# Statistics, silu and tile splits placed elsewhere around the norms of a two-layer hybrid backbone

## Chip, cores and metric

The kernel runs on one core of a Trainium2 chip, in one launch. The metric is the device time of an execution in microseconds. Engines are called PE (TensorE), DVE (VectorE), ACT (ScalarE), POOL (GpSimd) and SP (SyncE, which issues the DMAs).

## The reference, cut to what matters

Two layers work on 512 latent tokens and 256 context tokens, 1024 wide. A layer is a half-step SwiGLU, a token mixing (differential attention, a convolution and a Fourier part), and a second half-step SwiGLU. Each of these starts with an RMS norm that a shift and a scale modulate. Layer 1 needs no context output, so its second SwiGLU runs on latent tokens alone.

```python
def rmsnorm(x, g):
    y = xf * rsqrt(mean(xf * xf, axis=-1) + EPS)
    return y * g
def ffn_sublayer(s, m, i, g, wg, wu, wd):
    h = rmsnorm(s, g) * (1 + m[3*i+1]) + m[3*i]
    return s + 0.5 * m[3*i+2] * ((silu(h @ wg) * (h @ wu)) @ wd)
def hybrid_layer(x, ctx, ...):
    x, ctx = ffn_sublayer(x, ...), ffn_sublayer(ctx, ...)      # D_FF = 2816
    ... u = h @ w_in; attention, convolution, Fourier; y = concat @ w_out
    x = x + mx[5] * y                                          # ctx too in layer 0
    ctx = ffn_sublayer(ctx, ...)  (layer 0 only);  x = ffn_sublayer(x, ...)
```

## The kernel before

**Data.** Activations stand transposed, `xT` with 8 chunks `k` of 128 features by 768 tokens. Every fp32 product is made of three matmuls (`mm3`, lines L1171 to L1173): high by high, low by high and high by low part. So each operand is split into a high part (an ACT copy, `w_hi` or `h_hi`) and a low part (a DVE subtraction, `w_lo` or `h_lo`).

**Program order.** Every engine has its own program, written out by hand, and semaphores between them. PE works strictly in its order. Results go to 8 PSUM banks that are handed out in turn by a planner (`Plan.slot`): before a slot's first matmul PE waits (`wait_bank`) until the engine that read the bank's previous slot has freed it. Weights arrive through two raw buffers (SP issues the load when DVE's split has released a buffer) and stand, split, in a ring of 12 chunks.

**The four FFNs** are f = 0 to 3 (two per layer). An FFN has 11 groups of 256 hidden columns. Group 0 is made in `gate_up_first`: tokens are taken as a first tile (the context, 256 columns) and a second tile (the latent tokens, 512 columns), because the norm of the first is ready sooner. For f = 3 both tiles are 256 latent tokens. In the first tile PE makes a pass over the 8 chunks for the gate (both column halves c) and a second one for up; in the second tile it makes one pass for each c with gate and up together. Within these passes PE also makes `stat` for the second tile (L1194: a product with ones that sums the squares over the partitions), at the place that `STAT_AT` names.

For f in `FAST` (0, 1, 2) groups 2 to 10 use seven products of half-size blocks, `PRODUCTS` (1, 6, 5, 7, 2, 3, 4), in place of eight. Products 2, 3 and 4 accumulate into the banks of 1, 5 and 7, so PE has to wait until these were copied out: 1 and 5 by ACT (`gate_taken`, `up_taken`, L1801), 7 by DVE (`corner`). The routine `pair(x)` holds the order of two such groups and of the down projections of two earlier ones, for each engine.

**The end of an FFN.** The last group's up products give the hidden values of the right token half (`right_slots`) and of the left one (`left_slots`). PE then makes the last down projection, for the context tile first. DVE adds each result to `xT` (`add_one`, L2369), ACT squares it (L1732), POOL sums the squares over the chunks (`sqsum`, L1163). PE's `stat` sums over partitions, ACT takes the root (L1740), DVE the reciprocal (L2224, `over_rms`), then per chunk DVE scales (`tn`, L2234), ACT makes `h_hi` (L1748) and DVE `h_lo` (L2245). PE waits for each chunk's `h_lo`. Between these, ACT and DVE split the next stage's first tiles (`nxt[0]`, `nxt[1]`). After f = 0 and 2 the token mixing starts with `keys_first`, which has a `stat` of its own for the second tile.

**Silu** of group 0 is ACT's `std_silu` (L1855; `hidden`, L1782, for f = 3); it frees the gate's bank. DVE's `std_prod` (L2540) multiplies with the up result and frees that bank.

## Time and profile before

| what | value |
|---|---|
| median of 3 runs | 2739.49 us (2739.39 to 2739.58) |
| profiled execution, its own time | 2733.11 us |
| its span, first to last instruction | 2731.3 us |
| PE busy in it | 2606.2 us (95%) |
| DVE busy | 1973.8 us (72%) |
| ACT busy | 958.2 us (35%) |
| mean granted TensorE clock | 0.987 |

The profiled execution lies 6.4 us under the median, and its span 1.8 us under its own time. Positions in the text are us from the span's start. In it the stages lie so: f = 0 from about 50 to 592, mixing to 968, f = 1 to 1505, f = 2 to 2047, mixing to 2330, f = 3 to 2710.

### The profile page before, as it was taken

How to read it: one execution, taken by the hardware profiler on the slowest of the kernel's cores; microseconds unless marked ns; L12 is line 12 of the kernel's file. 1: busy time of each engine (PE TensorE's matmuls, PEld its weight loads, DVE VectorE, ACT ScalarE, POOL GpSimd, SP SyncE). 2: the span in 40 equal slices, each digit the busy share in tenths (PEclk: the TensorE clock that was granted, in tenths of full speed). 3: DMA queues.
4: the chain of work that ended last, by engine and by line, in shares of the span. 5: the costliest groups of instructions: out<-in, count | busy, mean ns of one | idle time of the engine just before them, and what ended most of it. 6: DMA issues, size and time to landing. Idle time of an engine off the chain costs nothing. (4 is left out here: it accounts for less than half of the span.)

```text
span 2731.3 us, 40276 instructions
## 1 busy us (share of the span) xinstructions
PE 2606.2 (95%) x14704; PEld 2355.3 (86%) x14704; DVE 1973.8 (72%) x3138; ACT 958.2 (35%) x1674; POOL 167.3 (6%) x316
## 2 busy tenths in 40 slices
PE   6999999989997999999999999999999988999998
PEld 4899999988955889999999799999987856888886
DVE  5688888888847278888888787777768665544445
ACT  4333432332157242432332424333423264322222
POOL 2000000020003200000001000000010013100001
PEclk8999999999999999999999999999999999999999
DMA  8134333322111113333333133334313111222221
GB/s 300 43 120 132 118 92 121 111 90 95 63 46 33 32 54 101 120 95 117 108 123 111 44 105 116 105 108 126 116 43 100 62 62 32 78 92 92 92 94 61
DMA packets 190672, 256.21 MB, mean 94 GB/s; under 512 B 7262, under 2 KB 130764, under 8 KB 190540
## 3 DMA queue, kind: packets, MB, share of 16 engines
q1 hardware_dynamic: 190540, 254.43, 29.2%
q8 instruction: 85, 1.39, 0.2%
q14 instruction: 47, 0.39, 0.0%
HBM read 252.31 MB, written 2.10 MB: 93 GB/s over the span
## 5 line engine op out<-in xcount | busy, mean ns | idle before, releaser
L1171 PE MATMUL ps<-h_hi,w_hi 128*128 128x384 f32 (+2 forms) x2440 | 844.5, 346 | 33.2 <-DVE h_lo L2245 17.8
L1173 PE MATMUL ps<-h_hi,w_lo 128*128 128x384 f32 (+2 forms) x2440 | 837.0, 343 | 0.0
L1172 PE MATMUL ps<-h_lo,w_hi 128*128 128x384 f32 (+2 forms) x2328 | 800.9, 344 | 0.0
L1171 PEld LDWEIGHTS ps<-h_hi,w_hi 128*128 128x128 f32 x2440 | 462.8, 190 | 82.6 <-issue 24.1
L1173 PEld LDWEIGHTS ps<-h_hi,w_lo 128*128 128x128 f32 x2440 | 462.9, 190 | 31.7
L1172 PEld LDWEIGHTS ps<-h_lo,w_hi 128*128 128x128 f32 x2328 | 441.6, 190 | 29.6 <-issue 1.0
L1723 ACT ACTIVATE w_hi<-raw 128x512 fp32r<-128x512 f32 x348 | 210.1, 626 | 350.7 <-PE ps L1173 272.0
L1171 PE MATMUL ps<-t_hi,w_hi 128*128 128x384 f32 x864 | 292.7, 339 | 0.0
L1173 PE MATMUL ps<-t_hi,w_lo 128*128 128x384 f32 x864 | 292.4, 338 | 0.0
L1172 PE MATMUL ps<-t_lo,w_hi 128*128 128x384 f32 x864 | 292.2, 338 | 0.0
L2300 DVE SCALAR_TENSOR_TENSOR side_acc<-side_raw,ccol,side_acc 128x512 f32<-128x512 f32 x364 | 258.0, 745 | 7.2 <-DMA side_raw<-in_w_ada 7.0
L2412 DVE TENSOR_TENSOR w_lo<-raw,w_hi 128x512 fp32r<-128x512 f32 x348 | 231.0, 683 | 16.5 <-ACT w_hi L1723 16.5
L1163 POOL TENSOR_TENSOR sqsum<-sqsum,sq 128x256 f32<-128x256 f32 (+1 forms) x98 | 99.1, 1014 | 2060.3 <-ACT sq L1732 2053.7
L1171 PE MATMUL ps<-even_hi,w_hi 128*128 128x384 f32 (+2 forms) x576 | 197.6, 343 | 4.8 <-DVE even_lo L2509 4.8
L1173 PE MATMUL ps<-even_hi,w_lo 128*128 128x384 f32 (+2 forms) x576 | 195.3, 339 | 0.0
L1172 PE MATMUL ps<-even_lo,w_hi 128*128 128x384 f32 (+2 forms) x576 | 194.4, 337 | 0.0
L2529 DVE SCALAR_TENSOR_TENSOR xT<-ps,gate,xT 128x384 f32<-128x384 f32 x360 | 151.2, 476 | 53.4 <-PE ps L1173 53.3
L2218 DVE TENSOR_TENSOR w_lo<-raw,w_hi 128x2048 fp32r<-128x2048 f32 x71 | 162.2, 2286 | 31.0 <-ACT w_hi L1712 30.9
L1723 ACT ACTIVATE w_hi<-w_sum 128x512 fp32r<-128x512 f32 x162 | 100.0, 627 | 201.1 <-DVE w_sum L896 107.3
L1712 ACT ACTIVATE w_hi<-raw 128x2048 fp32r<-128x2048 f32 x71 | 134.5, 1908 | 91.2 <-PE ps L1173 90.8
L1171 PEld LDWEIGHTS ps<-t_hi,w_hi 128*128 128x128 f32 x864 | 162.6, 188 | 0.3 <-issue 0.3
L1172 PEld LDWEIGHTS ps<-t_lo,w_hi 128*128 128x128 f32 x864 | 162.6, 188 | 0.0
(213 smaller groups left out, 3663.4 us busy)
## 6 DMA issues: line engine op xcount, KB each, us to landing
side_raw<-in_w_ada SPq DMA_DIRECT2D x240, 256.0 KB, 2.7
raw<-in_w_ffn_gate SPq DMA_DIRECT2D x44, 1024.0 KB, 5.3
raw<-in_w_ffn_up SPq DMA_DIRECT2D x44, 1024.0 KB, 5.4
raw<-in_w_ffn_down SPq DMA_DIRECT2D x44, 1024.0 KB, 5.1
raw<-in_w_in SPq DMA_DIRECT2D x14, 1024.0 KB, 5.2
ada_buf<-in_w_ada SPq DMA_DIRECT2D x12, 1024.0 KB, 12.7
raw<-in_w_out SPq DMA_DIRECT2D x8, 1024.0 KB, 5.1
raw<-in_w_in SPq DMA_DIRECT2D x8, 512.0 KB, 7.5
```

The lines of the kernel that those rows point to most:

```text
L1163: nc.gpsimd.tensor_tensor(sqsum[:, o:o + n], sqsum[:, o:o + n], sq[:, j % 2, o:o + n], ALU.add)\
L1171: mm(out, wh, xh, start=start, stop=False, skip_group_check=reopened)
L1172: mm(out, wh, xl, start=False, stop=False, skip_group_check=reopened)
L1173: return mm(out, wl, xh, start=False, stop=stop, skip_group_check=reopened)
L1712: act_fn(in_ring(w_hi, k0), raw_of(k0)[:], ACT.Copy).then_inc(w_hi_done, 1)
L1723: act_fn(ring_part(w_hi, key(g)), part_source(key(g)), ACT.Copy).then_inc(w_hi_done, 1)
L2218: tt(in_ring(w_lo, k0), raw_of(k0)[:], in_ring(w_hi, k0).bitcast(F), ALU.subtract).then_inc(w_split, 1)
L2300: ins = stt(out=side_acc[:, v, :], in0=side_raw[k % 2][:], scalar=c, in1=side_acc[:, v, :], op0=ALU.mult, op1=ALU.add)
L2412: tt(ring_part(w_lo, key(g)), part_source(key(g)), ring_part(w_hi, key(g)).bitcast(F), ALU.subtract)\
L2529: ins = stt(out=xT[:, j, o:o + n], in0=ps[:, bank_of(key(x)), at_:at_ + n], scalar=gate[:, f // 2, i, j, v:v + 1], in1=xT[:, j, o:o + n], ...
```

## The change

It reorders work on PE, ACT and DVE around the norms; no instruction is added or left out. In words:

- `STAT_AT`: the second tile's statistics move to chunk 5 of the gate pass for f = 1, to chunk 5 of the (now joint) pass for f = 2, and to the head of the up pass for f = 3.
- Last down projection of f = 0, 1, 2: the next norm's statistics move from behind chunk 1 to behind chunk 2 of the second tile. In `keys_first` they move from ahead of chunk 3 to ahead of chunk 4.
- `LAST_PRODUCTS`: the last group's up product 3 is made ahead of product 2, and DVE's `first_block` (which needs product 2) moves behind the right half.
- For f = 2 the first tile's gate and up passes become one pass over the chunks.
- Silu and product of the first tile are taken for both column halves ahead of the split of tile (G, f, 1).
- In `pair(2)` the splits of the down tile of group 1 move: on ACT all four behind `gate_taken(5)`, on DVE all four behind `corner`.

```diff
@@ -83,11 +83,12 @@
 MIX_SIDE = (0, NG - 1)
-STAT_AT = (None, 1, 1, 1)
+STAT_AT = (None, ("g", 5), ("gu", 5), ("u", 0))
 FAST = (0, 1, 2)
...
 PRODUCTS = (1, 6, 5, 7, 2, 3, 4)
+LAST_PRODUCTS = (1, 6, 5, 7, 3, 2, 4)
 SUM_OF = {5: 0, 6: 1, 3: 2}
@@ -284,7 +285,7 @@
         banks = {}
-        for n, p in enumerate(PRODUCTS):
+        for n, p in enumerate(LAST_PRODUCTS if (w, g) == ("U", NG - 1) else PRODUCTS):
             key = (w + "p", f, g, p)
@@ -311,7 +312,8 @@
-        if f and key == ("u", f, 0, 0, last_slots(f)[0]):
+        w = STAT_AT[f] and STAT_AT[f][0][0]
+        if f and key == (w, f, 0, 0, last_slots(f)[0]):
             q = (0, 2, 3, 5)[f]
@@ -322,7 +324,10 @@
         first, second = last_slots(f)
-        for key in [(w, f, 0, c, first) for w in "gu" for c in range(2)] + [(w, f, 0, c, second) for c in range(2) for w in "gu"]:
+        passes = [(w, f, 0, c, first) for w in "gu" for c in range(2)]
+        if f == 2:
+            passes = [(w, f, 0, c, first) for c in range(2) for w in "gu"]
+        for key in passes + [(w, f, 0, c, second) for c in range(2) for w in "gu"]:
             self.second_stat(f, key)
@@ -354,7 +359,7 @@
                 self.slot(("d", f, NG - 1, j, s))
-                if s == second and j == 1:
+                if s == second and j == 2:
                     self.slot(("stat", after, seg_order(after)[0]))
@@ -1253,7 +1258,7 @@
                         operands[p] = (t_hi[:, n], t_lo[:, n])
-                    for n, p in enumerate(PRODUCTS):
+                    for n, p in enumerate(LAST_PRODUCTS if (w, g) == ("U", NG - 1) else PRODUCTS):
                         wait_split(lambda x: (w, f, x, p), g, it)
@@ -1306,14 +1311,18 @@
                         o, n = PIECES[s][:2]
-                        for ws, cs_ in (("g", (0, 1)), ("u", (0, 1))) if s == first else (("gu", (0,)), ("gu", (1,))):
-                            if s == first and ws == "u":
+                        if s == second:
+                            passes = (("gu", (0,)), ("gu", (1,)))
+                        else:
+                            passes = (("gu", (0, 1)),) if f == 2 else (("g", (0, 1)), ("u", (0, 1)))
+                        for ws, cs_ in passes:
+                            if s == first and "u" in ws:
                                 wait_split(("U", f, 0))
...
                             for k in range(KD):
-                                if k == STAT_AT[f] and s == first and ws == "u":
+                                if (ws, k) == STAT_AT[f] and s == first:
                                     stat(q, second)
@@ -1394,7 +1403,7 @@
                         last.then_inc(products, 1)
-                        if s == second and j == (1 if f in FAST else 3):
+                        if s == second and j == (2 if f in FAST else 3):
                             stat(after, seg_order(after)[0])
@@ -1431,7 +1440,7 @@
                     for k in range(KD):
-                        if s == 1 and k == 3:
+                        if s == 1 and k == 4:
                             stat(q, 0)
@@ -1776,8 +1785,18 @@
                     pieces = sorted(last_slots(f)) if g == 0 else range(len(ss))
+                    if g == 0:
+                        s = last_slots(f)[0]
+                        o, n = PIECES[s][:2]
+                        for c in range(2):
+                            key = ("g", f, 0, c, s)
+                            wait_products(act, key)
+                            act_fn(sil[:, c, o:o + n], pt(key, n), ACT.Silu).then_inc(bank_free[bank_of(key)], 1)
+                        split(("G", f, 1))
                     for c in range(2):
                         for s, (o, n) in [(s, PIECES[s][:2]) for s in pieces]:
+                            if g == 0 and s == last_slots(f)[0]:
+                                continue
                             wait_products(act, lambda x: ("g", f, x, c, s), g, it)
@@ -1844,9 +1863,9 @@
-                def std_silu(g, c):
-
-                    for s in range(2):
+                def std_silu(g, c, ss_=(0, 1)):
+
+                    for s in ss_:
                         o, n = PIECES[s][:2]
@@ -1856,8 +1875,12 @@
+                    first, second = last_slots(f)
                     for c in range(2):
-                        std_silu(0, c)
+                        std_silu(0, c, (first,))
+                    split(("G", f, 1))
+                    for c in range(2):
+                        std_silu(0, c, (second,))
                     split(("U", f, 1))
@@ -1886,9 +1909,13 @@
                     gate_taken(1, x, it)
-                    parts("D", (0, 1), x - 1, it)
-                    gate_taken(5, x, it)
-                    parts("D", (2, 3), x - 1, it)
+                    if x == 2:
+                        gate_taken(5, x, it)
+                        parts("D", range(4), x - 1, it)
+                    else:
+                        parts("D", (0, 1), x - 1, it)
+                        gate_taken(5, x, it)
+                        parts("D", (2, 3), x - 1, it)
                     gate_corner(x, it)
@@ -1927,7 +1954,6 @@
                 if f in FAST:
-                    split(("G", f, 1))
                     first_hidden()
@@ -1943,7 +1969,6 @@
                     rounds[0] = LOOPS
-                    split(("G", f, 1))
                     hidden(0)
@@ -2530,9 +2555,9 @@
-                def std_prod(g, c):
-
-                    for s in range(2):
+                def std_prod(g, c, ss_=(0, 1)):
+
+                    for s in ss_:
                         o, n = PIECES[s][:2]
@@ -2551,10 +2576,11 @@
                         hid_low(x - 1, it)
-                    low("D", (0, 1), q, it)
+                    if x > 2:
+                        low("D", (0, 1), q, it)
                     side(p, (1,), it)
                     corner("G", x, it)
-                    low("D", (2, 3), q, it)
+                    low("D", (2, 3) if x > 2 else range(4), q, it)
                     weight_sum("U", x, (1, 2), it)
@@ -2612,10 +2638,10 @@
                         split(nxt[0])
-                        first_block(x)
                         right_slots(x)
...
                         hid_low_half(x, 1)
+                        first_block(x)
                         left_slots(x)
@@ -2661,10 +2687,13 @@
                 if f in FAST:
+                    first, second = last_slots(f)
+                    std_prod(0, 0, (first,))
+                    std_prod(0, 1, (first,))
                     split(("G", f, 1))
                     token_sums()
-                    std_prod(0, 0)
-                    std_prod(0, 1)
+                    std_prod(0, 0, (second,))
+                    std_prod(0, 1, (second,))
                     split(("U", f, 1))
```

## Rows read from the trace of the kernel before

**Rows 1.** The page's first part: busy time of each engine.

```profile
PE 2606.2 (95%) x14704; PEld 2355.3 (86%) x14704; DVE 1973.8 (72%) x3138; ACT 958.2 (35%) x1674; POOL 167.3 (6%) x316
```

**Rows 2.** Who PE waited for: us in total, times, longest.

```profile
PE ps L1171 <- DVE h_lo L2245: 17.8, 15, 3.1
...
PE ps L1194 <- POOL sqsum L1163: 12.8, 6, 5.7
...
PE ps L1171 <- ACT sil L1801: 7.4, 3, 2.8
...
PE ps L1171 <- DVE even_lo L2509: 4.8, 3, 1.7
...
PE ps L1171 <- issue: 4.5, 3, 2.3
...
PE ps L1171 <- ACT sil L1855: 0.7, 2, 0.4
```

**Rows 3.** Timeline, group 2 of f = 1 (start, length, instruction, idle before).

```profile
1051.88 1.15 ACT L1723 ACTIVATE w_hi<-raw 128x512 fp32r<-128x512 f32 x2 [4.44 <-DMA raw<-in_w_ffn_down]
...
1053.54 0.41 PE L1171 MATMUL ps<-h_hi,w_hi 128*128 128x384 f32 x1 [2.83 <-ACT sil L1801]
```

**Rows 4.** Timeline, group 0 of f = 1: POOL, PE and ACT.

```profile
969.94 2.60 POOL L1163 TENSOR_TENSOR sqsum<-sqsum,sq 128x512 f32<-128x512 f32 x1 [4.13 <-ACT sq L1732]
...
974.71 1.02 PE L1194 MATMUL ps<-sqsum,ones 128*128 128x512 f32 x2
...
982.32 0.47 PE L1171 MATMUL ps<-h_hi,w_hi 128*128 128x512 f32 x1 [1.56 <-DVE h_lo L2245]
...
994.10 0.87 ACT L1855 ACTIVATE sil<-ps 128x512 f32<-128x512 f32 x2
```

**Rows 5.** Busy time by stretch; PEclk is the third number from the end.

```profile
968.24:974.71 6.47, 6.47 (x55) 6.47 (x54) 2.95 (x2) 0.63 (x1) 2.60 (x1) 1.00 0.28 91
982.32:993.96 11.64, 11.64 (x48) 8.44 (x48) 10.28 (x14) 7.31 (x8) 0.00 (x0) 1.00 0.00 0
995.07:1006.23 11.16, 11.16 (x48) 8.90 (x48) 7.50 (x5) 0.64 (x2) 0.00 (x0) 1.00 0.42 141
...
1596.48:1602.49 6.01, 6.01 (x25) 6.01 (x26) 5.82 (x11) 2.97 (x7) 0.00 (x0) 0.72 0.58 164
...
2361.58:2369.07 7.49, 7.49 (x48) 7.27 (x48) 1.61 (x4) 0.95 (x3) 0.00 (x0) 0.77 0.40 142
```

**Rows 6.** Timeline, end of f = 0: DVE, PE and ACT.

```profile
569.16 0.56 DVE L2434 TENSOR_TENSOR prod<-ps,prod 128x384 f32<-128x384 f32 x1 [0.49 <-PE ps L1173]
...
583.16 0.67 PE L1194 MATMUL ps<-sqsum,ones 128*128 128x256 f32 x2 [1.64 <-POOL sqsum L1163]
...
585.95 0.47 ACT L1740 ACTIVATE std<-ps,epsc 128x256 f32<-128x256 f32 x1
```

**Rows 7.** Timeline, keys at the head of the first mixing: PE and ACT.

```profile
600.00 1.10 PE L1194 MATMUL ps<-sqsum,ones 128*128 128x512 f32 x2 [1.07 <-POOL sqsum L1163]
...
602.42 0.67 ACT L1740 ACTIVATE std<-ps,epsc 128x512 f32<-128x512 f32 x1
```

**Rows 8.** Timeline, group 0 of f = 2: DVE and PE.

```profile
1503.95 1.50 DVE L2245 SCALAR_TENSOR_TENSOR h_lo<-tn,mod,h_hi 128x256 fp32r<-128x256 f32 x1
...
1512.74 0.47 DVE L2245 SCALAR_TENSOR_TENSOR h_lo<-tn,mod,h_hi 128x256 fp32r<-128x256 f32 x1
...
1518.17 1.02 PE L1194 MATMUL ps<-sqsum,ones 128*128 128x512 f32 x2
...
1525.78 0.47 PE L1171 MATMUL ps<-h_hi,w_hi 128*128 128x512 f32 x1 [1.57 <-DVE h_lo L2245]
```

**Rows 9.** Timeline, group 0 of f = 3: POOL and PE.

```profile
2345.04 2.25 POOL L1163 TENSOR_TENSOR sqsum<-sqsum,sq 128x256 f32<-128x256 f32 x1 [3.19 <-ACT sq L1732]
...
2346.76 0.39 PE L1171 MATMUL ps<-h_hi,w_hi 128*128 128x256 f32 x1 [1.57 <-DVE w_lo L2218]
...
2361.58 0.36 PE L1171 MATMUL ps<-h_hi,w_hi 128*128 128x256 f32 x1 [2.28 <-issue]
```

## The prediction

> **What bounds the kernel now.** I began with the page's busy times [rows 1]: PE is busy for 95% of the span, DVE for 72%. So an edit is worth what it takes from PE's idle 125 us, or costs what it adds there. The list of who PE waited for [rows 2] says where that time lies. The reader is to see five kinds at the norms and heads of FFNs: 17.8 us on `h_lo` (the norm's last step), 12.8 us on POOL's sums of squares, of which 5.7 is one wait at the kernel's end that the diff leaves alone, so 7.1 on five others; 7.4 us on ACT's copy of a product (three times, once in each of f = 0, 1, 2), 4.8 us on the last group's low part (three times), 4.5 us called "issue" (three times) and 0.7 on silu (twice). The other idle time is in attention and the start. Then I read the timeline around each norm [rows 3, 4, 6 to 9], to see what would be late next, and the pace of PE by stretch [rows 5].
>
> **The change part by part.** Sums are made on the profiled execution, 2733.1 us (span 2731.3), which lies 6.4 us under the median of 2739.5; I subtract the same gain from both. The change only reorders, so no instruction has a price; waits have.
>
> *Group 2's third product, f = 0, 1, 2.* Product 3 goes into product 5's bank, which ACT must copy out first. In ACT's order the splits of two down parts stand ahead of that copy, and ACT sits idle for 4.44 us until their weights land; PE waits 2.83 us for the copy [rows 3]. With the copy ahead, nothing between it and the end of product 5 is outstanding: product 5 is two products of PE older than the wait. All three waits go, 7.4 us [rows 2]. What is late next would be product 4, which needs DVE's `corner`; DVE too loses its wait for the late down parts ahead of `corner`, so it keeps step. The down parts themselves land when they did, and are first needed behind eight down products. Gain 7.4; bounds 0, if DVE's later work gives it back, and 7.4.
>
> *First tile's silu.* In the second tile the last slot (up, second column half) has the bank of the first gate slot. ACT frees that bank after the high parts of the norm, a split of 2048 columns and silu of another tile, two silus that end at 994.97 [rows 4]: that is the "issue" wait, 4.5 us in three [rows 2]. The 0.7 us are the next slot's bank, the second column half's silu. The new order frees both before the split, whose inputs are older than the pass, and with the statistics' slot ahead of the gates (f = 1, 2) the last slot gets the statistics' bank. Behind the moved split wait DVE's low part, then SP's load into the freed raw buffer; ACT reaches the split after two 256-column silus, and the tile is needed only after the whole second pass of 11.16 us [rows 5]. So no price there. Gain 1.1 and 0.37 each for f = 1 and 2, 2.28 for f = 3 [rows 9]. For f = 3 the 0.4 us that would be saved behind it goes to the next tile's split, which still hangs on the pass's end: I count nothing.
>
> *f = 1, statistics in the gate pass.* The pass starts at 968.24 and runs 54 matmuls in 6.47 us, 0.12 each [rows 5]. Chunk 5 comes after 30, at 971.8. POOL's last sum ends at 972.54 [rows 4], so PE now waits 0.9 us, with the rest of both passes behind it; POOL is not sped up. The statistics (1.02) run at 972.7 in place of 974.7, so `h_lo` of the second tile comes 2.0 earlier, at 980.3. The other 66 matmuls take 7.9, so PE is through at 981.6 and goes on at once: 0.7 better than 982.32. The next pass, held to 11.64 by the norm's pace, can run in 11.16 [rows 5]: 0.5. Gain here 1.2, with the silu part 2.7. Bounds: 0 of the 1.2, if the sum comes later, and 1.6, if PE needn't wait.
>
> *Last group's products.* DVE is idle for 0.49 us until product 3 is there [rows 6]; made first, it is there when DVE comes. PE's restart comes that 0.49 and the 0.55 of `first_block` earlier. But the sums of squares start behind the left half, which now has `first_block` ahead of it: only about 0.5 of the 1.0 reaches the norm. f = 0 and 1: 0.5 each. f = 2 has no side work between and I see no idle time of DVE there: 0. Bounds: 0, and the whole 4.8.
>
> *Statistics behind chunk 2, and ahead of chunk 4 in the keys.* They look like 7.1 us. But the statistics that ran at 583.16 after a wait of 1.64 end at 583.83, and ACT takes the root only at 585.95, after a split, two squares and a table load [rows 6]. Later DVE scales, held by its own queue. So PE does one more chunk while it would have waited, arrives earlier at the keys, and waits there for `h_lo` instead. The same in the keys: statistics end at 601.1, the root starts at 602.42 behind the high parts [rows 7], and it wouldn't start sooner. I take 0; bounds 0 and 7.1. The reason is in DVE's rows: one `h_lo` of 256 columns takes 0.47 us, another 1.50 while POOL adds [rows 8].
> The Trainium skill (page "SBUF — State Buffer", section "Who interferes with whom") says that a DVE instruction with two SBUF inputs and a GpSimd instruction that reads SBUF exclude each other, the later one blocking in full. The trace agrees, with that 0.47 against 1.50. By that rule the norm's pace belongs to DVE and POOL, and these edits are worth 0; without it one would book the 7.1.
>
> *f = 2, one joint pass.* Before, gate and up passes followed one another and the statistics came at 1518.17, in the up pass. Now each chunk has 12 matmuls, 1.4 us at 0.12, and chunks come at that pace or slower, so PE follows `h_lo`. Chunk 4's is ready at 1513.21 [rows 8], with the 0.5 of the part above 1512.7; its matmuls end at 1514.2, and the statistics follow. POOL's sum is done before. ACT has made its last high part by about then, so the chain from statistics to restart keeps its 1525.78 - 1518.17 = 7.61: restart at 1521.8, a gain of 4.0, of which 0.5 is the part above. PE is through with the first tile at 1514.2 + 1.0 + 36 x 0.12 = 1519.5, so the norm decides. The up weights are needed 5 to 6 us sooner; their split stands ahead of the reciprocal in DVE's order, so it costs nothing. With the silu part 1.1 + 0.4: 5.5. Bounds 2, if the clock falls in the pass, and 6.
>
> *f = 3, statistics at the head of the up pass.* PE gets there at 2346.76, the sum is done at 2347.29 [rows 9]: PE waits some 0.65 us with the whole pass behind it, and the second tile's chunks aren't what it lacks. So 2.28 - 0.65 = 1.6.
>
> *Clock.* Two of the waits that go were followed by stretches at the lower level (1.2 GHz in place of 2.4): granted clock 0.72 over 6.01 us behind f = 2's copy wait, 0.77 over 7.49 us behind f = 3's silu wait [rows 5]. Lost there: 0.28 x 6.01 + 0.23 x 7.49 = 3.4 us, which should come back. Against it, PE now waits in fewer, longer pieces, by the sums above: 1.6 (the statistics' wait) on top of what it waits already ahead of each keys pass and of f = 2, 1.1 more in the middle of the keys, 2.3 in f = 2 (1521.8 - 1519.5), 0.65 on top of 1.57 in f = 3; I estimate some 2 us each. Each of these seven may bring a stretch such as that of 7.49, which cost 1.7. Ahead of a wait for `h_lo` it costs nothing, as at three of the seven; I take one of the rest, -2.
>
> Sum: 7.4 + 2.7 + 0.5 + 5.5 + 1.6 = 17.7, clock +1.4: **19 us**. The profiled execution would take 2714, the median 2720.5.
>
> **Rivals.**
> 1. *The statistics' waits are gained too* (the norm follows PE). For it: they are waits of PE like the others. Against it: the 2.1 us between statistics and root [rows 6]. 17.7 + 3.4 + 7.1 = 28: 2711.
> 2. *Gains are given back.* f = 0 to 2 are loops in which DVE has 72% [rows 1]; PE that starts 2 us earlier could meet DVE's splits later, so that the 7.4 comes back as waits on `w_lo`, or four of the longer waits each bring a slow stretch. Against it: in the loops PE waits nowhere now. 19 - 7.4 = 11.6, with two more slow stretches 8: 2728 to 2731.
> 3. *Slower: the clock.* PE's longer idle pieces drop it at all seven places, each for twice the stretch seen, 3.4 us each, 24 us, against 17.7 without any recovery: 2746. It decides from seven such places on; four leave it faster. For it: the 0.77 behind an idle time of 2.28 [rows 5, 9]. Against it: the passes right behind the waits of 1.56 and 1.10 us in f = 1 have 1.00 [rows 5].
> The Trainium skill (page "TensorE: Matmul & The Clock Gate", section "What's actually happening") says that the gate has only these two levels, and sets them by how busy PE has recently been. By that rule longer waits in one piece are worse than the same time in small ones; the trace shows it only in part, as said.
> 4. *It doesn't do what it says:* silu isn't what frees the bank, the 5.2 us of "issue" and silu stay. 19 - 5 = 14: 2725.5.
>
> **How the numbers follow.** The forecast, with rival 4 in it, 2715 to 2726: 0.64. Rival 1: 0.08. Rival 2: 0.18. No change to be measured: 0.07. Rival 3 and anything slower: 0.03. A difference under 0.2% (5.5 us) can't be told from none here. Range: 2713 to 2730.5; it leaves out rival 1, the last two and the tail of rival 2. Faster 0.90, same 0.07, slower 0.03.
>
> **What would show it.** In the changed profile: no wait of PE on L1801's copy at the three places; no "issue" waits behind the first pass of the second tile; f = 2's group 0 shorter by 5, f = 1's by 2 to 3; waits on the sums of squares much smaller, and those on `h_lo` larger by about as much; a new wait of 0.9 at f = 1's and of 0.65 at f = 3's statistics. I am wrong if `h_lo` waits don't grow (rival 1), if waits on `w_lo` turn up in the loops (rival 2), or if the granted clock's mean falls under the 0.987 of before (rival 3).

## The result, and the profile after

The kernel after takes 2717.32 us (median of 4 runs, 2712.58 to 2719.33), the one before 2739.44 us in the runs beside it: a ratio of 0.992, with a 95% interval of 0.9905 to 0.9934. It is faster by 22 us; 2720.5 was forecast, 2713 to 2730.5 the range. The profiled execution fell from 2733.11 to 2712.58 us, by 20.5; each lies under the median of its kernel, by 6.4 and 4.7 us.

Line numbers are those of the kernel after (`mm3` L1176 to L1178, statistics L1199, DVE's scaling L2259 and `h_lo` L2270). First, who PE waited for (us in total, times, longest), the answer to [rows 2]:

```profile
PE ps L1176 <- DVE h_lo L2270: 22.0, 13, 2.8
...
PE ps L1199 <- POOL sqsum L1168: 11.0, 6, 5.7
...
PE ps L1176 <- DVE even_lo L2534: 2.2, 3, 1.3
...
PE ps L1176 <- DVE w_lo L2243: 0.4, 1, 0.4
```

Three kinds of wait have left the list: ACT's copy of a product (7.4), the "issue" waits behind the second tile's first pass (4.5), silu (0.7, and another 0.4 in f = 3). Waits for the last group's low part fell from 4.8 to 2.2. Of the waits at the norms the one that grew is that for `h_lo`, by 4.2. At the five places that the prediction adds up to 7.1 the waits on the sum are now 2.4; two new ones, 0.68 in f = 1 and 2.24 in f = 3, come on top.

The end of f = 0 and the keys, PE and ACT on the timeline (start, length, instruction, idle before), to be held against [rows 6, 7]:

```profile
570.85 0.39 PE L1176 MATMUL ps<-even_hi,w_hi 128*128 128x256 f32 x1 [0.48 <-DVE even_lo L2534]
...
581.78 0.67 PE L1199 MATMUL ps<-sqsum,ones 128*128 128x256 f32 x2 [0.78 <-POOL sqsum L1168]
...
584.55 0.48 ACT L1749 ACTIVATE std<-ps,epsc 128x256 f32<-128x256 f32 x1
...
591.50 0.35 PE L1176 MATMUL ps<-h_hi,w_hi 128*128 128x256 f32 x1 [2.07 <-DVE h_lo L2270]
...
607.55 0.47 PE L1176 MATMUL ps<-h_hi,w_hi 128*128 128x512 f32 x1 [1.99 <-DVE h_lo L2270]
```

The reader is to see the trade: the waits on the sum fell from 1.64 and 1.07 to 0.78 and none, and the waits for `h_lo` in the same stretch grew from 0.72, 1.22 and 0.68 to 2.07, 1.22 and 1.99. The root still starts 2.1 us behind the end of the statistics.

Group 0 of f = 1 and f = 2, for [rows 3, 4, 8]; group 2's two copies run back to back:

```profile
966.64 2.59 POOL L1168 TENSOR_TENSOR sqsum<-sqsum,sq 128x512 f32<-128x512 f32 x1 [4.14 <-ACT sq L1741]
...
969.38 0.67 PE L1199 MATMUL ps<-sqsum,ones 128*128 128x512 f32 x1 [0.68 <-POOL sqsum L1168]
...
978.22 0.40 PE L1176 MATMUL ps<-h_hi,w_hi 128*128 128x512 f32 x1
...
987.03 0.66 ACT L1874 ACTIVATE sil<-ps 128x256 f32<-128x256 f32 x2
987.57 1.92 ACT L1721 ACTIVATE w_hi<-raw 128x2048 fp32r<-128x2048 f32 x1
...
1040.26 0.84 ACT L1820 ACTIVATE sil<-ps 128x384 f32<-128x384 f32 x2
...
1504.29 0.59 PE L1199 MATMUL ps<-sqsum,ones 128*128 128x512 f32 x1
...
1511.90 0.77 PE L1176 MATMUL ps<-h_hi,w_hi 128*128 128x512 f32 x1 [2.29 <-DVE h_lo L2270]
```

The two silus stand ahead of the split of 1.92, and in f = 1 PE enters the second tile's pass (978.22) without a wait. In f = 2 the statistics come without a wait, and 7.61 us later PE restarts: just the distance that [rows 8] show for the kernel before. Head of f = 3 (DVE, PE), for [rows 9]:

```profile
2326.89 2.28 DVE L2243 TENSOR_TENSOR w_lo<-raw,w_hi 128x2048 fp32r<-128x2048 f32 x1
...
2329.90 0.46 PE L1199 MATMUL ps<-sqsum,ones 128*128 128x256 f32 x1 [2.24 <-POOL sqsum L1168]
```

Four stretches for the clock (PEclk is the third number from the end), for [rows 5]:

```profile
1511.90:1524.00 12.10, 12.10 (x47) 9.90 (x48) 10.21 (x18) 7.77 (x10) 0.00 (x0) 0.87 0.00 0
1577.00:1584.00 7.00, 7.00 (x42) 7.00 (x41) 6.81 (x13) 3.62 (x7) 0.00 (x0) 1.00 1.00 350
2329.90:2338.00 8.10, 8.10 (x53) 8.05 (x54) 6.53 (x12) 3.15 (x7) 0.00 (x0) 0.79 0.41 129
2346.00:2354.00 8.00, 8.00 (x50) 7.16 (x50) 4.25 (x8) 4.75 (x5) 0.00 (x0) 1.00 0.39 132
```

Where the clock was low before (behind f = 2's copy, behind f = 3's first pass) it is 1.00 now, and it is under 1 behind the two longest new waits, 2.29 and 2.24 us (the second is not all POOL's: see stat_late3).

### The profile page after: what moved, and what is told of

It is laid out like the page before. It is cut to its first block and busy times, and to the rows that moved or that the text cites. A ratio compares the mean times of both kernels' runs of the same rounds, so it can differ in the third digit from the quotient of the medians.

```text
span 2710.8 us, 40273 instructions
## 1 busy us (share of the span) xinstructions
PE 2597.9 (96%) x14704; PEld 2353.0 (87%) x14704; DVE 1972.6 (73%) x3138; ACT 958.3 (35%) x1674; POOL 167.5 (6%) x316
## 3 DMA queue, kind: packets, MB, share of 16 engines
q8 instruction: 85, 1.39, 0.2%
## 5 line engine op out<-in xcount | busy, mean ns | idle before, releaser
L1176 PE MATMUL ps<-h_hi,w_hi 128*128 128x384 f32 (+2 forms) x2440 | 842.1, 345 | 23.3 <-DVE h_lo L2270 22.0
L1178 PE MATMUL ps<-h_hi,w_lo 128*128 128x384 f32 (+2 forms) x2440 | 836.0, 343 | 0.0
L1176 PEld LDWEIGHTS ps<-h_hi,w_hi 128*128 128x128 f32 x2440 | 462.1, 189 | 67.2 <-issue 22.5
L1178 PEld LDWEIGHTS ps<-h_hi,w_lo 128*128 128x128 f32 x2440 | 462.0, 189 | 31.8
L1176 PE MATMUL ps<-t_hi,w_hi 128*128 128x384 f32 x864 | 292.1, 338 | 0.0
L1178 PE MATMUL ps<-t_hi,w_lo 128*128 128x384 f32 x864 | 292.0, 338 | 0.0
L1176 PE MATMUL ps<-even_hi,w_hi 128*128 128x384 f32 (+2 forms) x576 | 197.6, 343 | 2.2 <-DVE even_lo L2534 2.2
L1178 PE MATMUL ps<-even_hi,w_lo 128*128 128x384 f32 (+2 forms) x576 | 195.2, 339 | 0.0
L1176 PEld LDWEIGHTS ps<-t_hi,w_hi 128*128 128x128 f32 x864 | 162.2, 188 | 0.0
## 6 DMA issues: line engine op xcount, KB each, us to landing
ada_buf<-in_w_ada SPq DMA_DIRECT2D x12, 1024.0 KB, 12.6
```

What stands on the lines that cost most here:

```text
L1176: mm(out, wh, xh, start=start, stop=False, skip_group_check=reopened)
L1178: return mm(out, wl, xh, start=False, stop=stop, skip_group_check=reopened)
```

## The experiments

Two measures are used beside the times. The first is the length of stages, from PE's rows: the start to group 2 of f = 0, from there to the first of the last down products, from there (norm and mixing) to the mixing's end statistics, the head of f = 1 to its group 2, and so on. It shows where a change acted; in stages that a kernel leaves alone it shows the clock of that one execution (up to 1.5 us in an FFN, 1.3 in the norm and head of f = 2, 5 in a mixing). Before in us, the others as differences:

| stage | before | after | pair_order | first_silu | joint_pass | stat_later | last_first |
|---|---|---|---|---|---|---|---|
| start to group 2 of f = 0 | 130.03 | +1.83 | +1.53 | +1.19 | +0.87 | +0.63 | +0.07 |
| f = 0, to last down | 442.66 | -3.67 | -2.63 | +0.05 | -0.07 | +0.09 | -0.96 |
| norm and mixing 0 | 378.68 | -1.46 | +0.16 | +0.26 | +0.32 | +0.20 | -1.34 |
| head of f = 1 | 90.76 | -3.41 | -0.03 | -2.00 | -0.04 | -0.02 | 0.00 |
| f = 1, to last down | 443.25 | -4.26 | -3.22 | +1.08 | +1.13 | +1.44 | +0.53 |
| norm and head of f = 2 | 100.18 | -3.97 | +1.33 | -2.84 | -5.34 | -0.77 | +1.17 |
| f = 2, to last down | 441.90 | -4.62 | -4.16 | +0.01 | -1.46 | +0.06 | -1.99 |
| norm and mixing 1 | 301.84 | +2.03 | +4.95 | 0.00 | +3.97 | +2.48 | +5.22 |
| f = 3 to the end | 402.04 | -3.03 | -2.32 | -3.60 | -1.65 | +0.10 | -2.28 |
| span | 2731.34 | -20.56 | -4.39 | -5.85 | -2.27 | +4.21 | +0.42 |

The second is the length of a norm, from the first of the last down products to the first product of the second tile. Behind f = 0 it is 36.26 to 36.28 us in the kernel before and in the four experiments of the table that leave the last group alone, so a few tenths count there. Behind f = 1, where the clock falls within the norm, it differs by up to 1.3 us in kernels that leave that norm alone:

| kernel | behind f = 0 | f = 1 | f = 2 |
|---|---|---|---|
| before | 36.26 | 40.40 | 36.25 |
| stat_later | 36.27 | 39.62 | 36.25 |
| last_first | 36.72 | 41.58 | 36.74 |
| joint_pass | 36.28 | 37.08 | 36.26 |
| after | 36.70 | 37.49 | 36.71 |
| stat_j5 | 38.69 | 39.59 | 37.86 |
| pool_short | 30.82 | 32.26 | 30.74 |
| pool_second | 32.34 | 33.67 | 32.34 |
| early_split | 36.53 | 37.47 | 37.22 |
| split_behind_adds | 36.56 | 37.36 | 36.61 |
| last_square_pe | 36.39 | 37.75 | 36.28 |

**pair_order**: the kernel before with the copy moved.

```diff
 def pair(x, it=None):                     # ACT
     gate_taken(1, x, it)
-    parts("D", (0, 1), x - 1, it)
-    gate_taken(5, x, it)
-    parts("D", (2, 3), x - 1, it)
+    if x == 2:
+        gate_taken(5, x, it)
+        parts("D", range(4), x - 1, it)
+    else: ...                             # as before; DVE's low parts likewise
```

> The kernel before with one part of the change: in group 2 ACT copies product 5 ahead of the splits of two down parts, and DVE makes its low parts of them later. Theory (the prediction's first term): PE's three waits on that copy, 7.4 us in the kernel before, are gone and come back nowhere; with the stretch at the lower clock behind f = 2's wait (1.7 us) the time falls by 7 to 9 us, to about 2731. Rival (given back): PE's earlier start in the loop returns as waits on DVE's splits or on the last groups' low parts, and the time falls by less than 2 us. In the profile the theory wants no idle time of PE over 0.2 us in group 2 of f = 0, 1, 2, and the three waits ahead of the last down products at their old 1.5 to 1.7 us.

Measured: 2728.05 against 2737.9 us, 0.9963 (0.9949 to 0.9976), -9.9 us. The waits are gone and nothing came back: the three stages lost 2.63, 3.22 and 4.16 us, the waits for the low part stay at 4.8. In f = 2 about 1.7 is clock. The theory holds and the rival falls; the fall is somewhat more than the 7 to 9 us expected, though these lie within its interval.

**first_silu**: the kernel before with the first tile's silus and products ahead of the split.

```diff
 def first_hidden():                       # ACT; DVE's std_prod likewise
+    for c in range(2): std_silu(0, c, (first,))
+    split(("G", f, 1))
-    for c in range(2): std_silu(0, c)
+    for c in range(2): std_silu(0, c, (second,))
```

> The kernel before with one part of the change: the first tile's silus and products of group 0 stand ahead of the next gate split, on ACT and DVE. Theory: the bank of the last slot of the second tile comes free before PE asks for it, so the three waits behind the first pass of the second tile (1.10, 1.07, 2.28) and the two of 0.37 and 0.38 behind them go, 4.8 to 5.2 us, and 1.7 more where the clock fell behind f = 3's; the time falls by 4 to 7 us. Rival (rival 4 of the prediction): something else holds that bank, the waits stay, and the time falls by less than 1 us. Second rival: the split, made later, is late for the next tile, and a wait on it of about 1 us in each FFN takes the place.

Measured: 2731.72 us, 0.9977 (0.9966 to 0.9987), -6.2 us. In f = 1 and 2 both waits are gone; in f = 3 of the 2.28 there is 0.20 left and a wait of 0.48 on the next tile's split has taken the place of silu's 0.39. Silu was what held the bank; rival 4 of the prediction falls. This kernel leaves f = 3's statistics where they were, and its waits in that group are 2.53 us, against 2.90 in the kernel after: by these two traces, moving them to the head of the up pass costs 0.4 us of waits there and gains nothing.

**joint_pass**: the kernel before with f = 2's joint first pass alone.

```diff
-STAT_AT = (None, 1, 1, 1)
+STAT_AT = (None, ("u", 1), ("gu", 5), ("u", 1))
+passes = (("gu", (0, 1)),) if f == 2 else (("g", (0, 1)), ("u", (0, 1)))
```

> The kernel before with one part of the change: in f = 2 the first tile's gate and up run in one pass over the chunks, with the second tile's statistics ahead of chunk 5 of that pass. Theory by the trace of the kernel after: there the statistics came 2.9 us earlier than in the kernel before, counted from the start of the last down products of f = 1, and the wait for the second tile's first chunk grew to 2.29 us; so the time falls by 2 to 3 us, and by some 1.5 more if the stretch at the lower clock in f = 2's pass is shorter. The prediction had 3.5 for this part. Rival: most of the fall in the kernel after comes from the other parts, and this one gives under 1 us.

Measured: 2730.94 us, 0.9979 (0.9970 to 0.9988), -7.0 us. The norm behind f = 1 is 3.3 us shorter; the stage lost 5.34, of which 2.0 lie behind the restart, where the "issue" and silu waits are gone here too (the statistics' new slot frees the bank, so first_silu and this one both count them). So this part alone is worth more than the 2 to 3 us that I expected of it from the kernel after, and about what the prediction gave it (3.5).

Part of this may be clock. In the kernel before the granted clock is 0.50 in a stretch inside this norm:

```profile
1509.19:1516.02 6.83, 5.86 (x25) 5.47 (x26) 6.23 (x11) 2.55 (x5) 1.66 (x2) 0.50 0.00 0
```

From the first tile's first product to the statistics the five traces with two passes have 11.73 to 13.88 us, and the clock fell in that stretch in all five. joint_pass, the kernel after, stat_late3 and split_behind_adds have 9.22 or 9.23, though the clock fell there in the last two. One pass is 2.5 to 4.7 us shorter in these traces; what two passes would take at the full clock none shows.

**stat_later**: the kernel before with the statistics of the first tile behind chunk 2, and of the second ahead of chunk 4.

```diff
-if s == second and j == (1 if f in FAST else 3):
+if s == second and j == (2 if f in FAST else 3):
     stat(after, seg_order(after)[0])
-if s == 1 and k == 3:
+if s == 1 and k == 4:
     stat(q, 0)
```

> The kernel before with one part of the change: the statistics of a norm's first tile run behind chunk 2 of the last down products in place of chunk 1, and those of the second tile ahead of chunk 4 of the keys in place of chunk 3. Theory (the prediction's zero): the norm's own chain (root, reciprocal, scaling) does not start sooner, so the five waits on the sums of squares, 7.1 us, shrink and those on the norm's last step grow by as much; the time moves by less than 2 us either way. Rival 1 of the prediction: the waits are gained, and the time falls by 5 to 7 us.

Measured: 2735.91 us, 0.9994 (0.9985 to 1.0003): no difference that can be told. PE's waits in all:

```profile
PE ps L1171 <- DVE h_lo L2245: 24.6, 14, 5.0
...
PE ps L1194 <- POOL sqsum L1163: 6.6, 4, 5.7
```

PE on the timeline behind f = 0:

```profile
583.92 0.45 PE L1194 MATMUL ps<-sqsum,ones 128*128 128x256 f32 x1 [0.28 <-POOL sqsum L1163]
...
609.68 0.47 PE L1171 MATMUL ps<-h_hi,w_hi 128*128 128x512 f32 x1 [1.78 <-DVE h_lo L2245]
```

The sum's waits fell by 6.2 us and those for `h_lo` grew by 6.8. The norms behind f = 0 and f = 2 have the same length to 0.01 us; that behind f = 1 is 0.8 shorter, as it is in first_silu, which leaves the statistics alone. PE only waits elsewhere.

**last_first**: the kernel before with product 3 ahead of 2 in the last up group, and `first_block` behind the right half.

```diff
-for n, p in enumerate(PRODUCTS):
+for n, p in enumerate(LAST_PRODUCTS if (w, g) == ("U", NG - 1) else PRODUCTS):
...
-first_block(x)
 right_slots(x); side_end(q); hid_low_half(x, 1)
+first_block(x)
 left_slots(x)
```

> The kernel before with one part of the change: the last up group makes product 3 ahead of product 2, and DVE makes its first block behind the right half. Theory of the prediction: PE starts the last down products 1.0 us earlier for f = 0 and 1 (some 0.4 for f = 2), the sums of squares don't follow it, and the time falls by 1 to 1.5 us. In the kernel after, PE's waits there fell by 1.04, 1.04 and 0.46. Rival: the earlier start carries through the norm and all 4.8 us of waits on the low part are gained. Second rival: the norm gives all of it back as waits on its last step, and the time stays.

Measured: 2734.2 us, 0.9993 (0.9984 to 1.0002). PE's waits ahead of the last down products fell from 1.52, 1.52, 1.74 to 0.48, 0.71, 1.27, and the norms behind f = 0 and 2 are 0.46 and 0.49 longer: net 0.6 of 1.04, and nothing for f = 2. That agrees with the prediction's 0.5 for f = 0 and 0 for f = 2, though the time by itself can't tell it from none.

**stat_late3**: the kernel after with later statistics in f = 1 and f = 3.

```diff
-STAT_AT = (None, ("g", 5), ("gu", 5), ("u", 0))
+STAT_AT = (None, ("g", 6), ("gu", 5), ("u", 3))
```

> The kernel after with the second tile's statistics ahead of chunk 6 in place of 5 for f = 1, and ahead of chunk 3 of the up pass in place of chunk 0 for f = 3. In the kernel after PE waits there for POOL's sum, 0.68 and 2.24 us, with work behind it that doesn't need the statistics; a chunk of the pass is 0.72 us. Theory: the waits go, the statistics run when they did, and the second tile's chain keeps step; the time falls by 1.5 to 3, up to 4.5 with the stretch at the lower clock behind the longer wait. Rival: the second tile's chunks are then late for PE, the waits move to the norm's last step, and the time stays.

Measured: 2715.84 us, 0.9921 (0.9907 to 0.9935); the kernel after has 0.992. PE in f = 3:

```profile
2330.63 0.38 PE L1176 MATMUL ps<-h_hi,w_hi 128*128 128x256 f32 x1 [1.57 <-DVE w_lo L2243]
...
2337.51 0.36 PE L1176 MATMUL ps<-h_hi,w_hi 128*128 128x256 f32 x1 [0.44 <-DVE h_lo L2270]
```

The theory is half right. In f = 1 the wait of 0.68 went, and the head is 0.57 shorter. In f = 3 I had read the 2.24 wrongly: 1.57 of it is the up weights' split, which the list hid behind the sum because the sum came last (DVE's split of 2.28 above ends at 2329.17, the statistics start at 2329.90). The statistics themselves cost 0.67, and all of it comes back: 0.44 on `h_lo` and the rest at two later places, so the waits of the group are 2.99 us against 2.90. The time itself can't tell the two kernels apart.

**stat_j5**: the kernel after with the first tile's statistics behind chunk 5.

```diff
-if s == second and j == (2 if f in FAST else 3):
+if s == second and j == (5 if f in FAST else 3):
```

> The kernel after with the first tile's statistics behind chunk 5 of the last down products in place of chunk 2, for f = 0, 1, 2. A chunk is 0.72 us, so PE doesn't wait for POOL's sum (0.78 in the kernel after) and the statistics run some 1.4 us later. Theory (the norm's chain is bound by ACT's split, squares and table load ahead of the root, and by DVE): the root starts some 2 us behind the statistics in the kernel after, so the norm doesn't notice; waits on the sums go, those on the norm's last step grow, the time moves by less than 1.5 us. Rival (the norm follows the statistics): 1.4 us later in each of three norms, 4 us slower.

Measured: 2718.72 us, 0.993 (0.9918 to 0.9942); the norms are longer by 2.0, 2.1 and 1.2 us. My step was wrong: the second tile's down chunks are 512 columns wide, six matmuls of 0.23, so a chunk is 1.4 us, and the statistics came 3.3 later. ACT's root shows what that means:

```profile
584.40 0.48 ACT L1749 ACTIVATE std<-ps,epsc 128x256 f32<-128x256 f32 x1 [1.15 <-PE ps L1199]
...
592.06 0.55 PE L1176 MATMUL ps<-h_hi,w_hi 128*128 128x256 f32 x1 [4.91 <-DVE xT L2394]
```

Counted from the first down product, the root is 1.2 later than in the kernel after, for statistics 3.3 later: the slack between them was 2.1 us, the figure read from [rows 6]. Within it statistics are free; beyond it the root follows. The norm grew by more than the root's 1.2: PE's first key product, the second line, waits here for one of DVE's additions to `xT` and not for `h_lo`. Such an addition is what frees a bank, and moving the statistics' slot also moves which bank the keys get. So the other 0.8 of the 2.0 us need not come from the root; the two were not parted.

**pool_short** and **pool_second**: the kernel after with POOL's sums cut to 16 columns, for both tiles or for the second alone.

```diff
+if s == seg_order(q)[1]:                  # pool_second; pool_short: always
+    n = 16
 nc.gpsimd.tensor_tensor(sqsum[:, o:o + n], sqsum[:, o:o + n], sq[:, j % 2, o:o + n], ALU.add)
```

> The kernel after, in which each of POOL's sums of squares adds 16 columns in place of all (256 or 512), so the norms' statistics lack most of their terms; every wait and signal is kept. Theory (norms are bound by DVE and POOL, which hold each other up): DVE's scaling and low parts of 256 columns, 1.35 to 1.50 us beside POOL's sums in the kernel after, take 0.47 to 0.49; about five such in a norm, 5 us, of which PE sees 2 to 3.5 in each of three norms; PE's waits on the norm's last step fall from 22 to 10 to 14 us and the time by 7 to 13 us. Rival (the norm is bound by ACT and the reciprocal, 1.74 and 3.35 us): only the waits on the sums go, 0.7 to 2.2 us in five places, and the time falls by less than 5 us.

> The kernel after, in which POOL's sums of squares add 16 columns for a norm's second tile alone (those statistics lack most of their terms); the first tile's sums are whole. The run with all sums short gained 20 us in the profiles (2710.8 to 2690.5), and in the norm behind f = 0 the second tile's first product came 5.9 us earlier behind the start of the last down products. Theory (contention): the second tile's sums are not late for anything, the root waits for ACT's high parts, so their whole effect is that DVE's instructions beside them take 1.3 to 1.5 us in place of 0.48; that is 3.5 to 4 of the 5.9 us, and the rest (2 us) is the first tile's sums, which hold up ACT's squares. The norm behind f = 0 then gains 3.3 to 4.2 us, the whole 10 to 15. Rival (lateness of the sums, not contention): the gain comes from the first tile's sums, and this run gains under 1.5 us in that norm, under 5 in all.

Measured: 2692.39 us, 0.9835 (0.9820 to 0.9850), and 2693.95 us, 0.9851 (0.9831 to 0.9871). The norms behind f = 0 are 5.9 and 4.4 us shorter. Most of the gain stays when the first tile's sums are whole: 12.6 of 17.1 us in the three norms of the table, and 18 of 20 us in the spans, which also hold the clock of each execution (0.991 in pool_second's, 0.989 in the others) and PE's last wait on a sum, at the kernel's end (5.7 us in the kernel after, 3.6 in pool_second, 4.0 in pool_short). The same two DVE instructions of the norm behind f = 0, in the kernel after (with the two sums of POOL beside them) and then in pool_second:

```profile
588.37 2.70 POOL L1168 TENSOR_TENSOR sqsum<-sqsum,sq 128x512 f32<-128x512 f32 x2 [1.15 <-ACT sq L1741]
...
588.60 1.35 DVE L2259 SCALAR_TENSOR_TENSOR tn<-xT,amul,rstd 128x256 f32<-128x256 f32 x1
...
589.87 1.48 DVE L2270 SCALAR_TENSOR_TENSOR h_lo<-tn,mod,h_hi 128x256 fp32r<-128x256 f32 x1
```

```profile
588.04 0.48 DVE L2261 SCALAR_TENSOR_TENSOR tn<-xT,amul,rstd 128x256 f32<-128x256 f32 x1
588.43 0.48 DVE L2272 SCALAR_TENSOR_TENSOR h_lo<-tn,mod,h_hi 128x256 fp32r<-128x256 f32 x1
```

And the groups of all such instructions, by line and shape (times, then busy us and mean ns, then idle before), again in the kernel after and in pool_second:

```profile
L2259 DVE SCALAR_TENSOR_TENSOR tn<-xT,amul,rstd 128x256 f32<-128x256 f32 x56 | 36.4, 655 | 1.1
...
L2270 DVE SCALAR_TENSOR_TENSOR h_lo<-tn,mod,h_hi 128x256 fp32r<-128x256 f32 x56 | 32.9, 587 | 3.6 <-ACT h_hi L1757 3.6
```

```profile
L2272 DVE SCALAR_TENSOR_TENSOR h_lo<-tn,mod,h_hi 128x256 fp32r<-128x256 f32 x56 | 26.9, 481 | 5.0 <-ACT h_hi L1759 5.0
...
L2261 DVE SCALAR_TENSOR_TENSOR tn<-xT,amul,rstd 128x256 f32<-128x256 f32 x56 | 26.7, 482 | 1.1
```

In the kernel after these 112 instructions take 69.3 us, in pool_second 53.6: 15.7 us of DVE's time, all in norms. In each of the three norms of the table the 16 instructions of the first tile take 12.0 us in the kernel after, five of them over 0.6 us, and 7.7 in pool_second and pool_short, none of them over 0.6: 4.3 us less, where pool_second's norms are 4.4, 3.8 and 4.4 us shorter. So nearly all of it reaches PE. The 1.4 to 1.6 us more of pool_short come from the first tile's sums, without a difference in these instructions. As the second tile's sums are not waited for ahead of its root in the norms behind f = 0 and 2 (ACT is still making the first tile's high parts), it is the time that the sums take from DVE that counts, not their lateness.

**early_split**: the kernel after with ACT's split moved into its idle time, and f = 1's statistics one chunk later (`STAT_AT` has ("g", 6) for f = 1).

```diff
 for half in (1, 0):
     if half == 0:
+        split(nxt[1])
         wait_freed(act, ("Up", f, x, 2))
...
 if f in FAST:
-    split(nxt[1])
     for j in range(2): square(q, second, j)
```

> The kernel after with two edits: for f = 0, 1, 2 ACT makes the high part of the next stage's second weight tile between the two halves of the last group's high parts, where it stood idle for 2.68 us, in place of between the first tile's squares and the second's; and f = 1's second statistics stand ahead of chunk 6 (0.6 us gained in the run with late statistics). DVE's low part keeps its place. Theory (the root of the first tile is held by ACT's split of 1.9 us ahead of it, not by the statistics): root and reciprocal come 1.7 us earlier, PE's wait on the norm's last step falls by as much in each of three norms; 5 to 6 us in all, about 2711 where the kernel after has 2717. Rival: the norm's pace is set behind the root, by DVE and POOL, and the earlier root gains under 0.5 us each; or the split in the earlier place delays the last group's high part, and PE waits longer ahead of the last down products.

Measured: 2709.14 us, 0.9899 (0.9883 to 0.9916). It is the lowest time of a kernel that computes everything, but its interval overlaps that of the kernel after, and the stages don't bear the theory out: the norms changed by -0.2, 0.0 and +0.5 us, the head of f = 1 gained 0.6, and the rest of the 4.2 us between the profiles lies in stages that it leaves alone (its runs had a granted clock of 0.988 to 0.989, those of the kernel after 0.984 to 0.989). Why the root came only 0.2 us earlier (DVE, POOL and ACT behind f = 0):

```profile
578.71 2.64 DVE L2243 TENSOR_TENSOR w_lo<-raw,w_hi 128x2048 fp32r<-128x2048 f32 x1
...
579.34 2.59 POOL L1168 TENSOR_TENSOR sqsum<-sqsum,sq 128x256 f32<-128x256 f32 x1
...
582.78 0.47 ACT L1749 ACTIVATE std<-ps,epsc 128x256 f32<-128x256 f32 x1 [1.62 <-PE ps L1199]
```

The same low part and the same sum in the kernel after:

```profile
580.91 0.73 POOL L1168 TENSOR_TENSOR sqsum<-sqsum,sq 128x256 f32<-128x256 f32 x1
...
582.23 2.29 DVE L2243 TENSOR_TENSOR w_lo<-raw,w_hi 128x2048 fp32r<-128x2048 f32 x1 [1.83 <-ACT w_hi L1721]
```

DVE's low part, now 1.9 us earlier counted from the first of the last down products, met POOL's last sum for the first tile and held it up: 2.59 us in place of 0.73. So the statistics came late by what the root had gained.

**split_behind_adds** and **last_square_pe** try to part the two; the first is early_split with one more edit, the second is the first with another.

```diff
-for j in range(2): add_one(j, second)     # DVE
-split(nxt[1])
-add_one(2, second)
+for j in range(3): add_one(j, second)
+split(nxt[1])
```

```diff
-mm(pt(key, n), ones[:], sqsum[:, o:o + n], start=True, stop=True)
+mm(pt(key, n), ones[:], sqsum[:, o:o + n], start=True, stop=False)   # second tile, f = 0, 1, 2
+mm(pt(key, n), ones[:], sq[:, (KD - 1) % 2, o:o + n], start=False, stop=True)
```

> The kernel of the run with the early split, with one more edit: DVE makes the second weight tile's low part behind three adds of the second tile's down products in place of two. In that run DVE's low part (2048 columns, 2.64 us) began 0.63 us ahead of POOL's last sum for the first tile, which took 2.59 us in place of 0.74 and kept PE's statistics waiting for 2.67 us. Theory (each holds the other up, in both directions): behind the third add the low part meets no sum of the first tile, the statistics run 1.8 us earlier, and the reciprocal, now behind the low part, 0.9 us earlier; 2 to 3 us in all, about 2706.5. Rival: the reciprocal is what DVE comes to late either way, the time stays within 1 us.

> The kernel of the run with the low part behind three adds, with one more edit: in the norms behind f = 0, 1, 2 the last of the second tile's eight squares is summed by PE, as a second product of ones into the statistics' bank, in place of a sum on POOL. Theory: one DVE instruction in each norm is no longer held up (1.49 to 0.47 us), PE's 1.0 us more falls into its waits on the norm's last step (1.2 and 2.0 us); about 1 us in each norm, 3 in all, about 2703.5. Rival: PE's extra product delays the root of the second tile or the keys as much as it saves: no change, or 1 us slower in each norm.

Measured: 2711.82 us, 0.9902 (0.9886 to 0.9917), and 2716.19 us, 0.9921 (0.9908 to 0.9935). Neither brought what its theory wanted; against the kernel after the norms moved by 0.1 to 0.4 us. In the first the statistics do come 1.9 earlier than in early_split (wait 0.79), but now POOL's next sum had begun first, and DVE's low part waited:

```profile
580.50 1.96 POOL L1168 TENSOR_TENSOR sqsum<-sqsum,sq 128x256 f32<-128x256 f32 x2
...
581.30 3.32 DVE L2243 TENSOR_TENSOR w_lo<-raw,w_hi 128x2048 fp32r<-128x2048 f32 x1
```

(The first line holds two sums, the second of which takes 1.27 us from 581.19.) The low part takes 3.32 in place of 2.29 us, and the reciprocal stands behind it. In the second, the norms behind f = 0 and 2 are 0.2 and 0.3 shorter again and that behind f = 1 0.4 longer. No version is shown to beat the kernel after by more than the runs are uncertain.

## Why the prediction was right, step by step

*Group 2's third product.* Forecast 7.4, all gained (pair_order). With clock and what a wait costs beyond its listed length (below) it was 9.9 by itself, of which about 1.7 is the clock of f = 2.

*First tile's silu.* The bank was what it was said to be. Forecast 1.5 us each for f = 1 and 2; by itself 2.0 in both, from the restart to group 2. For f = 3, 0.20 is left of the 2.28.

*f = 1's statistics.* Forecast a new wait of 0.9 and 2.7 for the head; measured 0.68 and 3.41. With the 2.0 of first_silu that leaves 1.4 for the statistics, where 1.2 was forecast; this part was not run alone.

*Last group's products.* Forecast 0.5, 0.5 and 0 of 1.0, 1.0 and 0.5; measured 0.6 for f = 0 and 0 for f = 2. For f = 1 it can't be parted from the joint pass.

*Statistics in the last down products and the keys.* Forecast 0; measured 0.01 us in the norms behind f = 0 and 2 (stat_later). Rival 1, which booked the 7.1, falls. The reason given had two halves. The slack of 2.1 between statistics and root is right (stat_j5). That DVE and POOL hold each other up there is right and was told too tamely: the second tile's sums alone are worth 3.8 to 4.4 us in each of the three norms (pool_second), and the exclusion undoes what one wins by moving ACT's split (early_split). The Trainium skill ("SBUF — State Buffer", "Who interferes with whom") also says that issue order decides who of the two blocks. The traces agree: POOL took 2.59 in place of 0.73 where DVE's low part began first, DVE 3.32 in place of 2.29 where POOL did.

*f = 2's joint pass.* Forecast: restart 3.0 earlier counted from the last down products (4.0 with the 1.0 that PE had won ahead of them). Measured 2.9. The distance from statistics to restart stayed at 7.61, as assumed. That the two agree so closely is in part luck: the norm of the kernel before holds the stretch at 0.50, which the prediction didn't list, and against the norms of the other traces with two passes (39.58 to 41.73) the gain would be 2.1 to 4.2.

*f = 3.* Forecast a wait of 0.65 for the sum and 1.6 us; measured 0.67 (stat_late3), and PE's waits in that group fell from 4.53 to 2.90. The whole gain is silu's: without the statistics' move it is 2.0 (first_silu).

*Clock.* Forecast 3.4 back, 2 lost. Both stretches are at 1.00 now. Behind the waits of 2.29 and 2.24 there are new ones, 0.13 x 12.1 + 0.21 x 8.1 = 3.3 us at most, so two of the seven places brought such a stretch, where I took one. Rival 3 wanted all seven. Of the first only some 1.0 us reaches the time: from the restart to group 2 of f = 2 the kernel after takes 58.72 us, joint_pass, with the clock at 1.00, 57.75. Whether a wait brings a stretch at the lower level differs from execution to execution, so this term is right in part by luck. The wait of 2.29 stands in nine traces, and the clock fell behind it in six. Behind f = 1's copy wait (2.5 to 2.9 us) it stayed at 1.00 in the kernel before and fell in all four experiments that leave this wait alone. The sign set for rival 3, a mean clock under 0.987, did turn up in three of the four runs of the kernel after (0.984, 0.985, 0.985; the profiled one has 0.989), but the time that goes with it did not. Runs of the kernel before have 0.983 to 0.991, so no gain of the mean clock is shown.

*The sum.* Without the stages that the diff doesn't touch (the start, and the mixings apart from the norms), 22.1 us were gained (20.56 + 1.83 - 1.90 + 1.57), where the terms gave 19. Some 0.8 of the difference is an accident: PE's wait for `xT` at the kernel's end fell from 2.21 to 1.39 us, and it is 1.38 to 2.18 in the experiments on the kernel before, none of which touches it. The term that was mis-sized is the price of a wait: I took its listed length. In the table, removing f = 0's copy wait of 2.24 gave 2.63 and f = 1's of 2.83 gave 3.22; removing f = 1's 1.10 and 0.37 gave 1.36 and 0.64 (first_silu, product by product). The granted clock is 1.00 in these stages of both traces. Eight waits went, 0.2 to 0.4 us each: some 2 to 3 us, an estimate from these four. Rival 2 falls too: no wait on `w_lo` turned up in the loops.

## What to carry to other kernels

A single pair of profiles can flatter a sum: here the clock behind one and the same wait fell in some executions and not in others. A wait on the way to a chain that another engine paces can be moved about at will and is worth nothing as long as it stays within that engine's slack; measure the distance from what PE delivers to when it is used, here 2.1 us, and compare the move with it. Waits that are an accident of order (a bank held by a copy that stands behind a late load, a silu behind a split) are worth their whole length and a little more. Where two engines hold each other up, as DVE and POOL do here, reordering only changed which of them waited; what counted is the work that they did at the same time.

## What the runs showed of the hardware that was not expected

- POOL's elementwise sums and DVE's two-input instructions on SBUF hold each other up in both directions: 0.48 us became 1.35 and 1.48 on DVE, 2.29 became 3.32; on POOL 0.73 became 2.59. DVE's additions of a PSUM result to `xT` kept their 0.75 us beside the same sums.
- Here a wait cost PE more than the idle time that is listed: 2.63 for 2.24, 3.22 for 2.83, 1.36 for 1.10, 0.64 for 0.37. A matmul of 384 columns is listed as 0.34 us long while the next one starts 0.18 later, so ahead of a wait the last one's end stands alone, and the idle time is counted from that end; in the first 3 us behind the wait of 2.83 another 0.2 was lost.
- The mean granted clock differs from execution to execution. Of the kernel before, two runs at 0.991 took 2730.68 and 2730.83 us, two at 0.983 2742.51 and 2742.59: 12 us, more than any single part of this change. Parts of 1 to 2 us could be told only in stages of the trace.
